# One-hot groups of the expert gates: iota read from SBUF, ring depths 4 and 2, and the 64 groups in loops

## What was changed

The copy of the iota to PSUM goes; the compares read it from SBUF, where the constants lie. `ha` has four buffers in place of three and `hb` two in place of three. The 64 groups, written out before on four engines, become loops: of four groups on TensorE, GpSimd and VectorE (whose last four groups stay written out), of two groups on ScalarE. Their waits count from registers, and the counters `g_ready` and `g_kept` start 4 and 2 ahead.

```diff
--- before.py
+++ after.py
@@ -70,8 +70,6 @@
 NXC = X_DIST + NT * T
 
 
-HOTS = 3
-G_BANKS = 2
 ORDER = [2, 3, 4, 5, 0, 1, 12, 13, 14, 15, 16, 17, 6, 7, 8, 9, 10, 11, 18, 19]
 N_A, N_GATE, N_POOL, N_SH, N_SB, N_SC, N_Q, N_K, N_V, N_MQ, N_MK, N_MV = 0, 2, 4, 6, 8, 10, 12, 14, 16, 18, 20, 22
 POSITION_MAJOR = (N_V, N_V + 1, N_MV, N_MV + 1)
@@ -223,10 +221,10 @@
     wgt = w(2, T)
     hot = Region(mem_["wring_"], WSLOTS * WSIZE + P * 2)
     hot.at = WSIZE + D
-    ha = hot(HOTS, 4, P)
-    hb = hot(HOTS, 4, P)
-    iota_ps = nc_ps[3][:, 0:P]
+    ha = hot(4, 4, P)
+    hb = hot(2, 4, P)
     GROUPS = T // 4
+    ROUND = 4
     out_e = big[:, 0:D]
     G = big[:, :].rearrange("p (t k) -> p t k", t=T)
 
@@ -331,7 +329,7 @@
                 for k in range(WSLOTS):
                     sp.wait_ge(s("w_used"), N_ALL + k - WSLOTS + 1)
                     if k == E_HOT:
-                        sp.wait_ge(s("g_ready"), GROUPS)
+                        sp.wait_ge(s("g_ready"), 4 + GROUPS)
                     sp.dma_start(wring[:, (N_ALL + k) % WSLOTS, 0:D], d_e[l, k]).then_inc(s(f"w_loaded{(N_ALL + k) % WSLOTS}"), 16)
                 with sp.Fori(0, NE // WSLOTS - 1) as i:
                     for e in range(WSLOTS):
@@ -548,18 +546,21 @@
                     last.then_inc(s("slots_turned"), 1)
 
 
-                for g in range(GROUPS):
-                    pe.wait_ge(s("first_gated"), g + 1)
-                    pe.wait_ge(s("second_hot"), g + 1)
-                    if g == 0:
-                        pe.wait_ge(s("slots_kept"), 1)
-                    if g >= G_BANKS:
-                        pe.wait_ge(s("g_kept"), g - G_BANKS + 1)
+                def gate_products(g, count):
+
+                    pe.wait_ge(s("first_gated"), count)
+                    pe.wait_ge(s("second_hot"), count)
+                    pe.wait_ge(s("g_kept"), count)
                     for j in range(4):
-                        last = nc.tensor.matmul(nc_ps[g % G_BANKS][:, j * P:(j + 1) * P], ha[:, g % HOTS, j], hb[:, g % HOTS, j], start=True, stop=True)
+                        last = nc.tensor.matmul(nc_ps[g % 2][:, j * P:(j + 1) * P], ha[:, g % 4, j], hb[:, g % 2, j], start=True, stop=True)
                     last.then_inc(s("g_ready"), 1)
 
-                pe.wait_ge(s("g_kept"), GROUPS)
+                with pe.Fori(0, GROUPS // ROUND) as i:
+                    for g in range(ROUND):
+                        gate_products(g, i * ROUND + (g + 1))
+
+
+                pe.wait_ge(s("g_kept"), 2 + T // 4)
                 pe.wait_ge(s("zeros"), 1)
                 for tt in range(NT):
                     for c in range(2):
@@ -747,10 +748,11 @@
                     last = nc.scalar.copy(slot[:, j], nc_ps[j][:, 0:T])
                 last.then_inc(s("slots_kept"), 1)
                 act.wait_ge(s("slots_kept"), 1)
-                nc.scalar.copy(iota_ps, iota).then_inc(s("iota_there"), 1)
-                for g in range(GROUPS):
-                    act.wait_ge(s("g_ready"), g + 1)
-                    nc.scalar.copy(G[:, 4 * g:4 * g + 4], nc_ps[g % G_BANKS][:, :].rearrange("p (a c) -> p a c", a=4)).then_inc(s("g_kept"), 1)
+                act.sem_inc(s("g_kept"), 2)
+                with act.Fori(0, T // 8) as i:
+                    for g in range(2):
+                        act.wait_ge(s("g_ready"), i * 2 + (g + 5))
+                        nc.scalar.copy(G[:, bass.ds(i * 8 + 4 * g, 4)], nc_ps[g][:, :].rearrange("p (a c) -> p a c", a=4)).then_inc(s("g_kept"), 1)
 
 
                 def high(k, slot_, loaded, free):
@@ -841,10 +843,14 @@
                                             ALU.mult).then_inc(s("hit_keyed"), 1)
 
 
-                for g in range(GROUPS):
-                    pool.wait_ge(s("first_hot"), g + 1)
-                    nc.gpsimd.tensor_tensor(ha[:, g % HOTS], ha[:, g % HOTS], slot[:, 2, 4 * g:4 * g + 4].unsqueeze(2).broadcast_to([P, 4, P]),
+                def gate_rows(g, position, count):
+                    pool.wait_ge(s("first_hot"), count)
+                    nc.gpsimd.tensor_tensor(ha[:, g % 4], ha[:, g % 4], slot[:, 2, bass.ds(position, 4)].unsqueeze(2).broadcast_to([P, 4, P]),
                                             ALU.mult).then_inc(s("first_gated"), 1)
+
+                with pool.Fori(0, GROUPS // ROUND) as i:
+                    for g in range(ROUND):
+                        gate_rows(g, i * (4 * ROUND) + 4 * g, i * ROUND + (g + 1))
 
             @block.vector
             def _(dve):
@@ -1083,23 +1089,29 @@
                 dve.wait_ge(s("slots_kept"), 1)
                 dve.wait_ge(s("w_used"), N_ALL)
 
-                dve.wait_ge(s("iota_there"), 1)
-
-                def first_hot(g):
-                    if g >= HOTS:
-                        dve.wait_ge(s("g_ready"), g - HOTS + 1)
-                    nc.vector.tensor_tensor(ha[:, g % HOTS], iota_ps.unsqueeze(1).broadcast_to([P, 4, P]), slot[:, 0, 4 * g:4 * g + 4].unsqueeze(2).broadcast_to([P, 4, P]),
-                                            ALU.is_equal).then_inc(s("first_hot"), 1)
-
-                first_hot(0)
-                for g in range(GROUPS):
+                def one_hot(out, half, position, ready):
+
+                    nc.vector.tensor_tensor(out, iota.unsqueeze(1).broadcast_to([P, 4, P]),
+                                            slot[:, half, bass.ds(position, 4)].unsqueeze(2).broadcast_to([P, 4, P]),
+                                            ALU.is_equal).then_inc(s(ready), 1)
+
+                dve.sem_inc(s("g_ready"), 4)
+                one_hot(ha[:, 0], 0, 0, "first_hot")
+                with dve.Fori(0, GROUPS // ROUND - 1) as i:
+                    for g in range(ROUND):
+                        dve.wait_ge(s("g_ready"), i * ROUND + (g + 2))
+                        one_hot(ha[:, (g + 1) % 4], 0, i * (4 * ROUND) + 4 * (g + 1), "first_hot")
+                        dve.wait_ge(s("g_ready"), i * ROUND + (g + 3))
+                        one_hot(hb[:, g % 2], 1, i * (4 * ROUND) + 4 * g, "second_hot")
+                for g in range(GROUPS - ROUND, GROUPS):
                     if g + 1 < GROUPS:
-                        first_hot(g + 1)
-                    if g >= HOTS:
-                        dve.wait_ge(s("g_ready"), g - HOTS + 1)
-                    nc.vector.tensor_tensor(hb[:, g % HOTS], iota_ps.unsqueeze(1).broadcast_to([P, 4, P]), slot[:, 1, 4 * g:4 * g + 4].unsqueeze(2).broadcast_to([P, 4, P]),
-                                            ALU.is_equal).then_inc(s("second_hot"), 1)
-                dve.wait_ge(s("g_kept"), GROUPS)
+                        dve.wait_ge(s("g_ready"), g + 2)
+                        one_hot(ha[:, (g + 1) % 4], 0, 4 * (g + 1), "first_hot")
+                    dve.wait_ge(s("g_ready"), g + 3)
+                    one_hot(hb[:, g % 2], 1, 4 * g, "second_hot")
+                dve.wait_ge(s("g_kept"), 2 + T // 4)
+
+
 
                 def gated(n, tile, ready, links):
                     dve.wait_ge(s("act_used"), ready)
```

## The program it belongs to

```python
def peer_ffn(xn, wq, subkeys, u_tab, v_tab):
    ...
    i1 = jnp.take_along_axis(top_i[..., 0, :], ci // PEER_TOPK, axis=-1)
    i2 = jnp.take_along_axis(top_i[..., 1, :], ci % PEER_TOPK, axis=-1)
    idx = i1 * PEER_N_KEYS + i2
    g = jax.nn.softmax(best, axis=-1)
    ...
        act = jax.nn.gelu(jnp.einsum('ckd,cd->ck', u_tab[ic], xc), approximate=False)
        return jnp.einsum('ck,ckd->cd', (gc * act).astype(v_tab.dtype), v_tab[ic])
```

## Baseline

| | before |
| --- | --- |
| median of 3 runs | 2814.92 us (2808.24 to 2816.14) |
| the profiled execution's own time | 2808.24 us |
| its span in the trace | 2806.4 us |
| granted TensorE clock, mean | 0.931 |
| PE busy | 2474.8 us (88%) |
| DVE busy | 1937.7 us (69%) |
| ACT busy | 1024.1 us (36%) |
| POOL busy | 639.5 us (23%) |

### Its profile

The page is one execution under the profiler, slowest core; times in us unless marked ns, Lnnn a source line. Parts: engine busy times, 40 slices in busy tenths (PEclk is TensorE's granted clock), DMA queues, the critical chain, the costliest instruction groups (busy, mean ns, idle before and its releaser), DMA issues. The chain is left out here.

```text
span 2806.4 us, 43313 instructions
## 1 busy us (share of the span) xinstructions
PE 2474.8 (88%) x15526; PEld 2229.4 (79%) x15528; DVE 1937.7 (69%) x3316; ACT 1024.1 (36%) x1578; POOL 639.5 (23%) x548
## 2 busy tenths in 40 slices
PE   7879369999999999888791899999999997788898
PEld 7748358999999999787581789999999996777897
DVE  7676997666666666586679976666666666659552
ACT  4321034444444444333210444444444444534322
POOL 4581263000000000056803710000000001526340
PEclk9869789999999999998895999999999998889898
DMA  5424103555555555443430045555555553333101
GB/s 198 143 102 161 38 0 109 191 181 191 183 190 183 190 182 189 142 171 135 150 128 8 1 153 190 182 191 182 190 183 190 183 189 127 114 108 135 67 1 38
DMA packets 107661, 392.25 MB, mean 140 GB/s; under 512 B 11952, under 2 KB 13360, under 8 KB 107184
## 3 DMA queue, kind: packets, MB, share of 16 engines
q1 hardware_dynamic: 107568, 391.02, 40.4%
HBM read 389.93 MB, written 1.05 MB: 139 GB/s over the span
## 5 line engine op out<-in xcount | busy, mean ns | idle before, releaser
L577 PEld LDWEIGHTS bank<-x_parts,chunk_parts 128*128 128x128 f32 x6144 | 772.0, 192 | 23.1 <-DVE chunk_parts L1114 3.5
L577 PE MATMUL bank<-x_parts,chunk_parts 128*128 128x256 f32 x6144 | 778.5, 283 | 2.5 <-DVE chunk_parts L1114 2.5
L1114 DVE TENSOR_TENSOR chunk_parts<-weight_ring,chunk_parts 128x1024 fp32r<-128x1024 f32 x512 | 625.4, 1222 | 196.2 <-ACT chunk_parts L760 196.2
L589 PE MATMUL bank<-chunk_parts,weight_parts 128*128 128x512 f32 x3072 | 744.7, 391 | 0.5 <-DVE chunk_parts L1114 0.5
L760 ACT CAST chunk_parts<-weight_ring 128x1024 fp32r<-128x1024 f32 x512 | 535.9, 1047 | 359.2 <-PE bank L589 359.2
L589 PEld LDWEIGHTS bank<-chunk_parts,weight_parts 128*128 128x128 f32 x3072 | 560.7, 188 | 106.8 <-issue 0.9
L1106 DVE TENSOR_TENSOR work<-work,big 128x256 f32<-128x256 f32 x256 | 163.0, 637 | 278.4 <-ACT work L764 278.4
L764 ACT ACTIVATE work<-bank 128x256 f32<-128x256 f32 x256 | 98.5, 385 | 466.2 <-PE bank L577 466.2
L1396 PE MATMUL bank<-x_parts,chunk_parts 128*128 128x256 f32 x1152 | 152.9, 297 | 26.0 <-POOL chunk_parts L1386 26.0
L1396 PEld LDWEIGHTS bank<-x_parts,chunk_parts 128*128 128x128 f32 x1152 | 150.0, 205 | 27.9 <-POOL chunk_parts L1386 12.6
L790 POOL MEMSET big<- 128x572 f32 x2 | 1.2, 576 | 739.7 <-issue 733.7
(11 more groups left out here) (357 smaller groups left out, 2824.1 us busy)
## 6 DMA issues: line engine op xcount, KB each, us to landing
weight_ring<-in_experts SPq DMA_DIRECT2D x512, 512.0 KB, 3.3
big<-in_ada SPq DMA_DIRECT2D x48, 512.0 KB, 4.0
weight_ring<-in_w_in SPq DMA_DIRECT2D x40, 512.0 KB, 4.3
weight_ring<-in_wq SPq DMA_DIRECT2D x32, 512.0 KB, 3.2
weight_ring<-in_gdn_in SPq DMA_DIRECT2D x32, 512.0 KB, 3.3
weight_ring<-in_w_out SPq DMA_DIRECT2D x16, 640.0 KB, 4.0
weight_ring<-in_lru_in SPq DMA_DIRECT2D x16, 512.0 KB, 3.3
weight_ring<-in_w_kv SPq DMA_DIRECT2D x8, 512.0 KB, 4.4
```

Of the source, the lines that this page charges most:

```text
L577: last = nc.tensor.matmul(nc_ps[2 + n % 2][:, 0:T], a[:, j * P:(j + 1) * P], xr[:, x, j], start=(j == 0 and a is hi and x == 0), stop=(j = ...
L589: last = nc.tensor.matmul(nc_ps[4 + 2 * tt + c][:, 0:512], wr[:, x, n % 2, tt * P:(tt + 1) * P], v[:, c * 512:(c + 1) * 512], start=False, ...
L1114: nc.vector.tensor_tensor(split[:, k % SPLITS, 1], wring[:, (N_ALL + k) % WSLOTS, 0:D], split[:, k % SPLITS, 0].bitcast(F32), ALU.subtract ...
```

## A guess before measuring

VectorE paces the 64-group stage; taking turns with GpSimd adds 1.04 to 1.16 us a group, 133 to 148 us over two layers, plus 5 to 10 us for loops, less under 1 us a layer: 2964 us (2930 to 3015).

## Measured

Slower: a run takes 3.4% more time than it did.

| | before | after |
| --- | --- | --- |
| median | 2814.97 us (2808.24 to 2816.14, 4 runs) | 2909.05 us (2904.41 to 2912.16, 4 runs) |
| span of the profiled execution | 2806.4 us | 2908.2 us |
| granted clock, mean | 0.931 | 0.918 |

The ratio is 1.0338 (95% interval 1.0316 to 1.0361): 94 us slower, outside the range of 2930 to 3015 us on its low side. The two profiled executions lie 102 us apart, as the one of before was the fastest of its four.

The account below looks back on a forecast made before the run.

Parts of the forecast that it names:

- the mechanism: In both layers' group stages, compares with two SBUF inputs and GpSimd's multiply take turns: 133 to 148 us more in all.
- The strongest rival: 512-element compares still overlap GpSimd, interleaving better than 2048-element ones: about 2815 or 2812 us; chance of within 0.3%: 0.04.
- the term for one group: In each of 64 groups a layer, two compares plus one whole multiply: 2.28 to 2.40 us against 1.24 before.
- the check that looked exact: On the earlier 2048-element compares (L1062) beside GpSimd's L840: 4.16 + 2.29 = 6.45 us, against 6.49 us each took.
- the base: Group stage before the change: VectorE paces at 0.62 us a compare, 1.24 us a group of two.
- the rest of the change: Loops' waits on registers and branches, with queued work to hide them: 5 to 10 us in all, a guess.
- could not hide the loss: The fourth ha buffer cannot hide the turn-taking, since VectorE and GpSimd would be full between them.
- The risk named for the high side: TensorE, busy half the stage, may get a lower clock; at half speed its 2.3 us a group would about set the pace.
- the products of a group: TensorE's work in each group: four products of 0.287 us, 1.15 us a group, running beside VectorE at no cost.

## Review

### Why the prediction was right in its mechanism and wrong in its size

The prediction said that VectorE and GpSimd would take turns once the compare reads both its operands from SBUF, and forecast 2964 us (2930 to 3015). The kernel took 2909.05 us, against 2814.97 before: 94 us more where 149 were forecast.

**Main cause of the 94 us: the iota in SBUF, and nothing else of the change.** The compare then has two SBUF inputs, and it and GpSimd's multiply, which reads SBUF too, exclude each other. Moving the iota alone in the kernel before gave 2909.12 us; putting it back into PSUM in the changed kernel gave 2805.09 us. With GpSimd's multiply left out and both operands of the compare in SBUF, the kernel took 2802.95 us and a compare 681 ns, against 1100 ns on the mean beside the multiply; with half the multiply it took 2853.99 us (one run). The loss follows the other engine's work, not the compare's own speed.

**Right: the mechanism, which the trace of before showed.** There a 2048-element compare with the iota in SBUF ran beside GpSimd multiplies and lasted 6.58 us in place of 2.29, and a 256-element operation on two SBUF operands lasted 3.98 us. That was the evidence for the direction. The strongest rival, that 512-element operations would overlap where 2048-element ones do not, did not come true: of the two compares of a group, one lasts 1.52 us.

**Wrong: the term for one group.** It was set to 2.28 to 2.40 us, as two compares (0.62 us each by busy time, or 0.68 by duration) plus a whole multiply of 1.04 us. Measured: 2.05 us. Two compares without a multiply beside them take 1.20 us, so the multiply adds 0.85 us, not 1.04; half a multiply adds 1.62 - 1.20 = 0.42 us, half of it. At these two sizes what is paid in turns goes with the multiply's elements (0.85 us / 512 is 1.66 ns each), and the rest of its 1.04 us record overlaps the compares. The timeline of the changed kernel puts that overlap at both ends, by an estimate that takes each record to be as long as it is alone: the multiply ends 0.90 us after the record of the compare that held it back (401.12 to 402.02), so 0.14 us of its 1.04 lie beside that compare; and the compare that it held back ends 0.55 us after it, so 0.13 us of that one's 0.68 lie beside the multiply. With the 0.08 us by which the two compares' records overlap each other, 2.40 - 0.35 is the 2.05 us.

**Luck: the check that looked exact.** The prediction tested its sum on a pair of 2048 elements, 4 x 1.04 + 2.29 = 6.45 us against 6.49 measured. The compare of that pair, in the kernel before, is this one:

```profile
343.30 6.58 DVE L1062 TENSOR_TENSOR big<-big,constants 128x2048 f32<-128x2048 f32 x1
```

The multiply stretched it by 6.58 - 2.29 = 4.29 us. At 512 elements it stretches a compare by 1.52 - 0.68 = 0.84 us, and four times that is 3.36 us. So an element of that other multiply costs more than one of this, and the agreement at 2048 elements could not bear out the price at 512. Why it costs more was not measured.

The Trainium skill ("Perfetto Trace Analysis", section "Per-instruction lifecycle: what the profiler-reported window actually captures") advises timing GpSimd by the start-to-start spacing of instructions, not by reported durations; the runs agree: spacing gives 0.85 us a multiply where the record says 1.04. By the Trainium skill ("SBUF — State Buffer", section "SBUF: two separate sides") the lock is held for the whole instruction. If that were the whole record a group would take 1.20 + 1.04 = 2.24 us or more; 2.05 us was measured, so the measurement decides for a hold shorter than the record.

**Wrong by a little: the base.** The group before was taken as 1.24 us from VectorE's busy time. Its starts give 1.28 us in the steady part, since VectorE paused 0.15 us in every second group for a free `ha` buffer, and its whole stage of 84.8 us is 1.33 us a group with the beginning and the end. The measured increase is 132.6 - 84.8 = 47.8 us a stage, 0.75 us a group, against 1.04 to 1.16 forecast. That difference, the group's price and the base together, is 0.29 to 0.41 us times 128, or 37 to 52 us of the 55 us missed; the price alone (2.28 to 2.40 against 2.05 us) is 29 to 45 of them. The rest is the 5 to 10 us that the next part is about.

**Wrong in a small term: the rest of the change.** 5 to 10 us were allowed, as a guess, for loops and register waits. They showed no cost: with the iota in PSUM, new ring depths alone gave 2805.54 us, depths and loops together 2805.09 us. The four `ha` buffers are worth 10 us with the iota in PSUM, as they take away VectorE's 0.15 us pause in every second group. The prediction said that they could not hide the loss; that holds, and beside the turns the gain is worth nothing: with the iota in SBUF the kernel took 2909.12 us with the old depths and 2909.05 us with the new. A compare that starts late is then held back for less time, and the group still takes 2.05 us.

**TensorE.** The risk named for the high side was a lower clock that would let the products set the pace. The granted clock of the stage did fall, to 0.82 from 0.96. TensorE was then busy 92.2 us for 64 groups, 1.44 us each (1.15 before), still below 2.05 us; a slow one, from 401.22 us, took 1.95. From the third on, the multiplies start 2.05 us apart at a granted clock of 0.76 (368 to 388 us) as at 0.83 (388 to 488 us), so the clock set nothing. The prediction had read the products of a group as four of 0.287 us; the trace has eight records of 0.287 us a group, which overlap, and the sum of 1.15 us was right only because they overlap by about half.

### What to carry to other kernels

An operand's place is part of an instruction's cost: before moving a small constant out of PSUM to save a copy, ask which engine runs beside the reader. Here a once-a-layer copy of 0.27 us bought 104 us (2909.05 against 2805.09 us with the same loops and depths). When two engines turn out to exclude each other, price the turn from the spacing of instruction starts at the same size, or leave a margin below the sum of the durations. And a kernel's waits can hide a second gain: with a fourth `ha` buffer and the iota kept in PSUM the kernel is about 10 us faster than before (0.3%).

### What the runs showed of the hardware that I had not expected

- VectorE's wait for GpSimd does not appear as idle time: in the stage of the changed kernel it has 2.0 us of idle in 132.6, and its compares' records grow from 681 to 1100 ns. "100% busy" meant blocked there.
- Only one of the two compares in a group is stretched (1.52 us; the other lasts 0.68 us, and its successor starts 0.61 us after it as usual), and GpSimd's record grows by 0.28 us (1321 against 1041 ns).
- The granted clock of TensorE was lower where the products came further apart: over 400 to 440 us it was 0.83 with groups every 2.05 us, and 1.00 with groups every 1.62 us and every 1.20 us. It cost this kernel nothing in the stage.
- One execution of one kernel took 5560.73 us with a granted clock of 1.000 in the record, while its matmuls lasted 1.7 to 1.9 times as long (484 against 283 ns for those of the first expert product, 722 against 379 ns for the queries'; the first two are means, the others medians). The same kernel took 2802.95 us afterwards. The cause is open; the granted clock alone did not show it.
